# Expert weights in 192 transfers of 2 MB through nine slots, in place of 384 of 1 MB through eighteen

**Profile.** One profiled execution on the slowest core, in us unless ns is written; L12 is line 12 of the kernel. 1 busy time (PEld: TensorE's weight loads), 2 busy tenths in 40 slices (PEclk: granted clock), 3 DMA queues, 4 the chain that ended last, 5 costly groups with the idle time before them and its releaser, 6 DMA issues.

```text
span 2689.1 us, 27043 instructions
## 1 busy us (share of the span) xinstructions
PE 2372.0 (88%) x11244; PEld 1567.0 (58%) x11244; DVE 948.9 (35%) x1323; ACT 497.4 (18%) x1067; POOL 1024.7 (38%) x497
## 2 busy tenths in 40 slices
PE   5999968999999998898899997699988888888886
PEld 4778837888777865576678886533323232332322
DVE  4664664565111056665613453302110101111012
ACT  2324232111001034575311101000000000000001
POOL 5444605888777753443458886000000000000000
PEclk9999979999999999999999999699999999999999
DMA  4111201332222210111312225399999999999997
GB/s 142 65 48 48 91 4 48 103 101 95 93 94 80 94 63 32 47 33 51 107 63 94 95 94 208 144 417 418 417 418 417 418 417 417 417 416 417 418 417 285
DMA packets 172342, 527.43 MB, mean 196 GB/s; under 512 B 9955, under 2 KB 92092, under 8 KB 139452
## 3 DMA queue, kind: packets, MB, share of 16 engines
q1 hardware_dynamic: 169008, 521.17, 50.0%
q10 hardware_dynamic: 3211, 4.51, 0.5%
HBM read 523.56 MB, written 2.10 MB: 195 GB/s over the span
## 4 chain that ended last, share of the span: by engine, by line
PE 71%; DMA 13%; DVE 11%; ACT 2%; issue 2%; ACTq 0%; POOL 0%; SPq 0%; DVEq 0%; POOLq 0%
PE ps L1307 9%; PE ps L1308 9%; PE ps L1309 9%; PE ps L1767 8%; PE ps L1740 7%; DMA hT<-in_w_exp_up 5%; PE ps L1460 5%; DMA arena<-in_w_exp_up 4%; DMA ring<-in_w_exp_up 4%; PE ps L1323 3%; PE ps L1325 3%; PE ps L1324 3%; PE ps L1701 2%; PE ps L1725 1%; PE ps L1516 1%
## 5 line engine op out<-in xcount | busy, mean ns | idle before, releaser
L457 POOL TENSOR_TENSOR w_hi<-ring,one 128x1024 fp32r<-128x1024 f32 x208 | 403.2, 1939 | 525.4 <-PE ps L1309 283.7
L460 POOL TENSOR_TENSOR w_lo<-ring,w_hi 128x1024 fp32r<-128x1024 f32 x222 | 543.9, 2450 | 58.0 <-ACT w_hi L778 41.6
L1307 PE MATMUL ps<-h_hi,w_hi 128*128 128x512 f32 x864 | 345.5, 400 | 8.5 <-DVE h_lo L885 5.9
L1309 PE MATMUL ps<-h_hi,w_lo 128*128 128x512 f32 x864 | 337.1, 390 | 0.0
L1308 PE MATMUL ps<-h_lo,w_hi 128*128 128x512 f32 x864 | 337.1, 390 | 0.0
L552 POOL TENSOR_TENSOR arena<-arena 128x512 f32<-128x512 f32 x8 | 8.4, 1047 | 837.3 <-PE ps L1713 797.4
L1740 PE MATMUL ps<-ring,arena 128*64 128x512 f32 x944 | 212.6, 595 | 42.4 <-DMA ring<-in_w_exp_up 41.6
L1740 PE MATMUL ps<-arena 128*64 128x512 f32 x848 | 191.8, 595 | 40.0 <-DMA arena<-in_w_exp_up 40.0
L1307 PEld LDWEIGHTS ps<-h_hi,w_hi 128*128 128x128 f32 x864 | 162.6, 188 | 50.2 <-DVE h_lo L885 6.7
L1308 PEld LDWEIGHTS ps<-h_lo,w_hi 128*128 128x128 f32 x864 | 162.7, 188 | 36.7 <-issue 4.3
L1309 PEld LDWEIGHTS ps<-h_hi,w_lo 128*128 128x128 f32 x864 | 162.6, 188 | 34.3
(11 more groups left out here) (297 smaller groups left out, 3876.8 us busy)
## 6 DMA issues: line engine op xcount, KB each, us to landing
arena<-in_w_exp_down SPq DMA_DIRECT2D x66, 1024.0 KB, 20.0
ring<-in_w_exp_gate SPq DMA_DIRECT2D x59, 1024.0 KB, 24.0
ring<-in_w_exp_up SPq DMA_DIRECT2D x59, 1024.0 KB, 25.4
arena<-in_w_exp_gate SPq DMA_DIRECT2D x53, 1024.0 KB, 21.9
arena<-in_w_exp_up SPq DMA_DIRECT2D x53, 1024.0 KB, 23.3
ring<-in_w_exp_down SPq DMA_DIRECT2D x52, 1024.0 KB, 22.0
ring<-in_w_in SPq DMA_DIRECT2D x34, 1024.0 KB, 5.1
ring<-in_ffn_w_up SPq DMA_DIRECT2D x22, 1024.0 KB, 5.0
```

The lines of the kernel that those rows point to most:

```text
L457: nc.gpsimd.tensor_tensor(hi, w, one[:].unsqueeze(2).to_broadcast(list(w.shape)), ALU.mult).then_inc(w_high, 1)
L460: nc.gpsimd.tensor_tensor(lo, w, hi.bitcast(f32), ALU.subtract).then_inc(w_split, 1)
L1307: mm(o, w[0][:, k, :], h[0][:, k, 0:ntok], start=(k == 0), stop=False)
L1309: last = mm(o, w[1][:, k, :], h[0][:, k, 0:ntok], start=False, stop=(k == KT - 1))
```

**Old kernel.**

- median of 3 runs: 2691.1 us (2689.13 to 2691.26)
- the profiled execution: 2690.93 us
- its span in the trace: 2689.1 us
- PE busy: 2372.0 us, 88% of the span
- DMA, mean over the span: 196 GB/s
- TensorE clock granted, mean: 0.966 of full speed

**Computes.**

```python
def expert_choice_ffn(h, w_router, w_gate, w_up, w_down):
    ...
    g, idx = lax.top_k(jnp.swapaxes(aff, 1, 2), cap)   # cap = 2 * 512 / 16 = 64
    xe = h[bidx, idx]
    a = jnp.einsum('becd,edf->becf', xe, w_gate)
    u = jnp.einsum('becd,edf->becf', xe, w_up)
    ye = jnp.einsum('becf,efd->becd', jax.nn.silu(a) * u, w_down)
    ye = ye * g[..., None].astype(ye.dtype)
    return jnp.zeros_like(h).at[bidx, idx].add(ye)
```

**Modification.** The expert weights go in transfers of 2 MB, 12 for an expert, through nine slots of 2 MB in the same places of SBUF. The first eight transfers of an expert alternate between gate and up and hold 256 rows each: two groups of 128 rows, so 8 KB twice to each partition, from rows that lie 1 MB apart. The last four hold four groups of 128 rows of w_down. Rows, bytes and PE's matmuls are as before; PE finds its half or quarter of a transfer through `expert_w`. `e_chunks` is still raised at the same 24 places of an expert, and `given_back` says which count stands for the last use of a slot. What is loaded ahead is the same 18 MB at the same conditions.

```diff
-ES = 18
+ES = 9
...
-        eslot = ([ring[:, 6, :], ring[:, 7, :], ar(4096, SLOT), ar(6144, SLOT), ar(21504, SLOT), ar(23552, SLOT)]
-                 + [ring[:, i, :] for i in range(6)]
-                 + [ar(27136, SLOT), ar(29184, SLOT), hflat[:, 0:SLOT], hflat[:, SLOT:2 * SLOT],
-                    ar(17408, SLOT), ar(19456, SLOT)])
+        eslot = ([ring[:, 6:8, :].rearrange("p s n -> p (s n)"), ar(4096, 2 * SLOT), ar(21504, 2 * SLOT)]
+                 + [ring[:, i:i + 2, :].rearrange("p s n -> p (s n)") for i in (0, 2, 4)]
+                 + [ar(27136, 2 * SLOT), hflat, ar(17408, 2 * SLOT)])
...
-        ECH = 48
+        ECH = 24
...
-                q, c = n // ECH, n % ECH
-                a, i = c // 24, c % 24
-                e = 2 * q + a
-                dst = eslot[n % ES]
-                if i < 16:
+                e, i = n // 12, n % 12
+                if i < 8:
                     w, k = (wg_e, wu_e)[i % 2], i // 2
-                    src = w[e, k * P:(k + 1) * P, :]
+                    src = w[e, 2 * k * P:2 * (k + 1) * P, :].rearrange("(j p) n -> p j n", p=P)
                 else:
-                    src = wd_e[e, (i - 16) * 2 * P:(i - 15) * 2 * P, :].rearrange("(j p) n -> p j n", p=P)
-                    dst = dst.rearrange("p (j n) -> p j n", j=2)
+                    src = wd_e[e, (i - 8) * 4 * P:(i - 7) * 4 * P, :].rearrange("(j p) n -> p j n", p=P)
+                dst = eslot[n % ES].rearrange("p (j n) -> p j n", j=src.shape[1])
                 sp.dma_start(dst, src).then_inc(elanded[n % ES], 16)
 
+            def given_back(n):
+
+                e, i = n // 12, n % 12
+                return 24 * e + (4 * (i // 2) + 3 + i % 2 if i < 8 else 16 + 2 * (i - 8) + 2)
...
             for n in range(ES, NEC):
-                sp.wait_ge(e_chunks, n - ES + 1)
+                sp.wait_ge(e_chunks, given_back(n - ES))
                 expert_chunk(n)
...
             def expert_w(n):
 
-                pe.wait_ge(elanded[n % ES], dense_landed[n % ES] + 16 * (n // ES + 1))
-                return eslot[n % ES]
+                e, i = n // 24, n % 24
+                if i < 16:
+                    c, part = 2 * (i // 4) + i % 2, i // 2 % 2
+                else:
+                    c, part = 8 + (i - 16) // 2, i % 2
+                m = 12 * e + c
+                pe.wait_ge(elanded[m % ES], 16 * (m // ES + 1))
+                return eslot[m % ES][:, part * SLOT:part * SLOT + SLOT]
```

More of the change, by code:

```diff
@@ L207, in build @@
         landed = [sem(f"landed{i}") for i in range(RS)]
-        elanded = [landed[i - 6] if 6 <= i < 6 + RS else sem(f"elanded{i}") for i in range(ES)]
+        elanded = [sem(f"elanded{i}") for i in range(ES)]
         w_high, w_highA, w_split, w_used = (sem(n) for n in ("w_high", "w_highA", "w_split", "w_used"))
@@ L359, in build @@
         by_act = range(stage["mem"] + 2, stage["gate"])
-        dense_landed = [16 * len(range(i - 6, NCH, RS)) if 6 <= i < 6 + RS else 0 for i in range(ES)]
-        ECH = 48
+        ECH = 24
         NEC = ECH * PAIRS
@@ L390, in expert_chunk @@
             def expert_chunk(n):
-                q, c = n // ECH, n % ECH
-                a, i = c // 24, c % 24
-                e = 2 * q + a
-                dst = eslot[n % ES]
-                if i < 16:
+                e, i = n // 12, n % 12
+                if i < 8:
                     w, k = (wg_e, wu_e)[i % 2], i // 2
-                    src = w[e, k * P:(k + 1) * P, :]
+                    src = w[e, 2 * k * P:2 * (k + 1) * P, :].rearrange("(j p) n -> p j n", p=P)
                 else:
-                    src = wd_e[e, (i - 16) * 2 * P:(i - 15) * 2 * P, :].rearrange("(j p) n -> p j n", p=P)
-                    dst = dst.rearrange("p (j n) -> p j n", j=2)
+                    src = wd_e[e, (i - 8) * 4 * P:(i - 7) * 4 * P, :].rearrange("(j p) n -> p j n", p=P)
+                dst = eslot[n % ES].rearrange("p (j n) -> p j n", j=src.shape[1])
                 sp.dma_start(dst, src).then_inc(elanded[n % ES], 16)
+            def given_back(n):
+                e, i = n // 12, n % 12
+                return 24 * e + (4 * (i // 2) + 3 + i % 2 if i < 8 else 16 + 2 * (i - 8) + 2)
             sp.wait_ge(g_ps, 2 * NB * KT)
-            for n in range(4):
+            for n in range(2):
                 expert_chunk(n)
             sp.wait_ge(m_done, NB * KT)
-            for n in range(4, 6):
-                expert_chunk(n)
+            expert_chunk(2)
             sp.wait_ge(w_split, NH)
-            for n in range(6, 10):
+            for n in range(3, 5):
                 expert_chunk(n)
             sp.wait_ge(wo2_ps, 8)
-            for n in range(10, 14):
+            for n in range(5, 7):
                 expert_chunk(n)
             sp.wait_ge(rt_ps, 1)
-            for n in range(14, 16):
-                expert_chunk(n)
+            expert_chunk(7)
             sp.wait_ge(h2_done, TT)
-            for n in range(16, ES):
-                expert_chunk(n)
+            expert_chunk(8)
             for n in range(ES, NEC):
-                sp.wait_ge(e_chunks, n - ES + 1)
+                sp.wait_ge(e_chunks, given_back(n - ES))
                 expert_chunk(n)
```

**Forecast.** The DMA stream of expert weights was taken as the bound, with PE having 8.6 us to spare per expert. 2690.93 + 3.43 + 3.39 - 1.6 = 2696.15, beside the median 2696.3 us; range 2690.5 to 2702.

**Outcome.** Run time stayed within half a per cent, up by 0.28%.

| | before | after |
|---|---|---|
| median of 20 runs each | 2688.24 us (2682.76 to 2691.26) | 2695.99 us (2690.09 to 2698.72) |
| ratio of the times, with 95% interval | | 1.0028 (1.0021 to 1.0034) |
| the profiled execution, its span | 2690.93, 2689.1 us | 2695.52, 2693.7 us |
| mean granted clock of TensorE | 0.966 | 0.958 |

The change makes the kernel 0.28% slower, 7.5 us (5.6 to 9.1). The forecast was 2696.3 us. It hits the time better than the difference: 2691.1 us, its base, was the median of three runs, and the median of 20 is 2.9 us lower. The forecast difference was 5.2 us.

The account below looks back on a forecast made before the run.

Parts of the forecast that it names:

- The start: Start of the expert stream: first slot comes back at count 3 instead of 1, so the first waiting transfer issues +3.43 us later.
- The end: After the last up chunk lands, two steps of k remain for PE instead of one: +3.39 us.
- The length: Duration of the weight stream: 183 transfers fewer save completion packets at 9 ns each, -1.6 us.
- its bound of nothing: Lower bound on the stream's saving from fewer completion packets: nothing; the other bound was 20 ns each, -3.7 us.
- The middle: Between the stream's ends: PE waits half as often, 2.9 us instead of 1.3, at full clock, covered by 8.6 us slack.
- the rival with 0.10: PE's clock falls in the doubled waits; slack covers the middle, only the last block pays: +2.4 us, 2698.7; chance 0.10.
- Larger transfers run faster: Rival on the expert stream: larger transfers make the kernel faster, 2684 us at 75 ns per transfer; chance 0.08.
- The order of rows costs: Rival on gate and up transfers: jumps between rows 1 MB apart cost +8.6 us, no saving, 2706 us; chance 0.10.
- Less than the sum arrives: Rival: last w_down might begin less cold, or one hitch of 1.5 us fall away; 2693.3 us; chance 0.08.
- at their old distances: After the last gate and up steps, transposes and w_down follow at the same distances as before.
- What was to show it: Expected signs: first issue 3.4 us later, half the waits at clock 1.00, expert 0.1 us less, end 3.4 us more.
- signs of being wrong: An expert at 60.0 us or less or over 60.5 without hitch, or DMA share below 1 from 1760 to 2650 us.

Follow-up runs that it names:

- a_start: The changed kernel with the first four transfers that wait for a slot issued as 1 MB halves; 1.0011 of before, 2692.84 us.
- b_end: The changed kernel with the last expert's last gate and up transfers issued as 1 MB halves; 1.0014 of before, 2692.82 us.
- c_both: The changed kernel with 1 MB halves for the first four waiting transfers and the last gate and up pair; 0.9998 of before, 2689.94 us.
- e_down: The kernel before, with each 1 MB w_down transfer issued as two of 512 KB, so more completions; 1.0002 of before, 2689.32 us.
- d_jump: The kernel before, with gate and up transfers taking rows 64 KB apart, tokens' features picked in the same order; 1.0016 of before, 2695.20 us.
- f_taper: The kernel before, with 512 KB halves for the first four waiting transfers and the last gate and up pair; 0.9995 of before, 2685.92 us.
- g_warm: f_taper plus three unread matmuls in PE's idle stretch before the last expert's transposes; 0.9981 of before, 2683.96 us.

**Why the prediction was right, and where it was not.**

- **The time: partly luck.** 2696.3 was forecast and 2695.99 measured, but two misses cancel in it: the base was 2.9 us too high, and the difference of 5.2 us lies below the measured 7.5 (5.6 to 9.1). The mechanism, a loss at both ends of an untouched stream, is what the runs show.
- **The start, +3.43: right.** 3.44 in the rows of after, and a_start takes it back.
- **The end, +3.39: right.** 3.42 in the rows; b_end and c_both take it back, up to the 0.35 that PE's last four steps now need, and b_end less what the clock cost in its profile.
- **The length, -1.6: the step that failed.** The price of a completion was taken from that of a data packet, "since both are packets of one queue". The runs show a price that can't be told from nothing: 727.22 us for twelve experts with 144 transfers fewer, 727.22 with 96 more, 727.14 before. In place of -1.6 the stream took +0.53, nearly all of it in the first four experts, for a reason that stays open; a_start, with the same 2 MB in the middle, has +0.04. The term belonged at its bound of nothing, and the sum at +6.8, which lies inside the interval of the measured difference (5.6 to 9.1). The Trainium skill, "DMA: Bandwidth & Descriptors", section on the anatomy of one DMA, has the semaphore write at about a cycle; the section is on DMAs that GpSimd issues, while these are issued by SP, and the traces agree as far as they reach, to about 1 ns. What w_down's 72 ns per MB are due to stays open: not completions by e_down, and not jumps by d_jump; the data packets of 4 KB are left, untested.
- **The middle, "at clock 1.00": wrong, without a price here.** Behind waits of 2.9 us the clock falls in many blocks; a stretch of an expert shows 0.94, where before, with waits of 1.3, it is 1.00. It was the rival with 0.10. It was right that PE's slack covers it there, though not all of the 8.6 us can: in the stretch of the earlier trace rows PE waits 7.8 us for transfers and 1.1 us for VectorE. Its price at the end, "only the last block pays", was put at 2.4 us; b_end's profile shows that path, with 1.71. In after the two steps behind the last landing ran at full speed (7.01), so it cost nothing. The Trainium skill, "TensorE: Matmul & The Clock Gate", on how this bites in real kernels, warns of loops that wait for DMA between bursts; the trace agrees in kind, with 8.78 us for 32 matmuls instead of 7.09, though the waits of 2.9 us here are shorter than the 3 to 5 us of the page's example.
- **Larger transfers run faster: no.** 417 GB/s and a DMA share of 1.02 with 1 MB and with 2 MB; a_start's stream takes 906.70 us and before's 906.66.
- **The order of rows costs: no.** d_jump's and after's pace are before's.
- **Less than the sum arrives: no, a little more.** The last w_down began 1.2 us slower, not faster (granted clock 0.53 in its first 16 matmuls, 0.70 before), against "at their old distances", and e_down has the same without the change.
- **What was to show it.** The later first issue, half as many waits, the 60.2 us for an expert and the 3.4 us at the end, up to the gate scores, were all seen. Not seen were the clock and the 0.1 us less for an expert. Of the signs of being wrong, the DMA share stayed at 1.01 or 1.02 in every stretch from 1760 to 2640 us, and the expert above took 60.26.

**What to carry to other kernels.**

In a stream that keeps the DMA engines full, as here with 1 and 2 MB, the size of a transfer matters only at its two ends: a larger one gives its first slot back later, and leaves more work behind the last landing. So find where the stream starts and ends, use small pieces there and whatever is convenient in the middle; six transfers in halves took the loss away. And look at the waits beside the path: where they grow, the clock may fall, which costs only from the point where no wait is left that can shrink.

**What was not expected of the hardware.**

- The cost of completions in this full queue can't be told from nothing: 96 more transfers made 0.08 us in 727. Rows of 8 KB that lie 64 KB or 1 MB apart ran at the pace of neighbouring ones.
- Waits of 2.9 us between blocks of 7 us let TensorE's clock fall in some blocks and not in others: 32 matmuls take 7.09, 8.78 or 10.05 us. With waits of 1.3 us between steps of 3.65 every 60 us stretch of before from 1800 to 2640 us shows 1.00. Why some blocks and not others I did not find out.
- A strided read in the matmuls that pick the tokens takes 64 of them from 9.55 to 15.51 us. The clock isn't the reason: near or at full clock 45 matmuls run in the 5 us from 1730 on before (0.97), and 40 in 9 us in d_jump (1.00).
- About every fourth expert takes some 1.5 us longer, in all kernels (spread over two or three of them in after, d_jump, e_down, f_taper and g_warm), and twelve experts sum up to the same 727.1 to 727.2 us in before, after, a_start and e_down. Its cause is open, as is that of the spread of the dense part's end.
